# In each gather turn the dot, the diagonal and the row sum come first, the piece of other work second

## What was changed

In three loops, those of TensorE, ScalarE and VectorE, the call of `beside` moves from before the turn's own operation to behind it. No operation is added or removed, and the gathers' order on GpSimd stays.

```diff
@@ TensorE @@
                 for k in range(TOPK):
-                    beside(phase, k)
                     if phase >= 0:
                         accumulate(phase, k)
+                    beside(phase, k)
@@ VectorE @@
                 for k in range(TOPK):
+                    dot(phase + 1, k)
                     beside(phase, k)
-                    dot(phase + 1, k)
                 weights(phase + 1)
```

## The computation

```python
def peer_ffn(h, w_pq, peer_keys, peer_u, peer_v):
    q = (ht @ w_pq).reshape(T, PEER_HEADS, 2, PEER_HALF)
    sub = jnp.einsum('thpc,hpnc->thpn', q, peer_keys)
    s_top, i_top = lax.top_k(sub, PEER_TOPK)
    ...                                    # 16 x 16 candidates, the best 16 of them
    expert = jnp.take_along_axis(cand_i, pos, axis=-1)
    gate = jax.nn.softmax(best_s, axis=-1)
    def chunk(args):                       # 128 tokens
        xc, ec, gc = args
        u = jnp.take(peer_u, ec, axis=0)
        act = jax.nn.gelu(jnp.einsum('cd,ckd->ck', xc, u))
        vv = jnp.take(peer_v, ec, axis=0)
        return jnp.einsum('ck,ckd->cd', gc.astype(xc.dtype) * act, vv)
```

## The kernel as it stood

| what | value |
|---|---|
| median of three runs | 1662.07 us (1658.68 to 1663.0) |
| the profiled execution, its own time | 1651.35 us |
| its span in the profile | 1648.9 us |
| TensorE busy | 1408.3 us, 85% of the span |
| VectorE busy | 737.5 us, 45% |
| GpSimd busy | 560.1 us, 34% |
| ScalarE busy | 313.6 us, 19% |
| queue of the gathers | 293.63 MB, 46.5% of the 16 DMA engines' span |

### Profiler output for the unedited kernel

The page is one execution under the profiler, slowest core; times in us unless marked ns, Lnnn a source line. Parts: engine busy times, 40 slices in busy tenths (PEclk is TensorE's granted clock), DMA queues, the critical chain, the costliest instruction groups (busy, mean ns, idle before and its releaser), DMA issues.

```text
span 1648.9 us, 17770 instructions
## 1 busy us (share of the span) xinstructions
PE 1408.3 (85%) x6100; PEld 999.2 (61%) x6100; DVE 737.5 (45%) x1887; ACT 313.6 (19%) x829; POOL 560.1 (34%) x530
## 2 busy tenths in 40 slices
PE   7999998468987877767859777789999999999997
PEld 6867788234544533333424332258888888888876
DVE  4125424867655646666765665324343322110013
ACT  1131103312211121112201121124222221110002
POOL 0000000677677566677766777610000000000000
PEclk8899999689999999888989999999999999999999
DMA  9745543799999999999999999955333323443422
GB/s 395 296 166 191 223 164 125 263 373 374 346 392 408 391 383 409 375 374 367 367 390 350 363 368 363 360 217 189 128 121 133 127 89 126 150 145 133 151 102 72
DMA packets 115265, 431.25 MB, mean 262 GB/s; under 512 B 13056, under 2 KB 14976, under 8 KB 113280
## 3 DMA queue, kind: packets, MB, share of 16 engines
q0 software_dynamic: 75456, 293.63, 46.5%
q1 hardware_dynamic: 39744, 136.79, 22.9%
HBM read 429.33 MB, written 1.05 MB: 261 GB/s over the span
## 4 chain that ended last, share of the span: by engine, by line
PE 67%; issue 8%; another core or an unknown queue 6%; POOL 6%; DMA 6%; DVE 4%; ACT 3%; DVEq 0%; ACTq 0%; POOLq 0%
PE ps_M L829 18%; PE ps_T L632 9%; PE ps_T L633 8%; PE ps_M L390 7%; PE ps_M L910 7%; DMA ring<-in_peer_v,arena 4%; PE ps_M L841 4%; POOL ring L1078 3%; POOL arena L1065 3%; PE ps_M L610 2%; PE ps_M L400 2%; PE ps_M L582 2%; PE ps_S L411 1%; DVE tmp L1728 1%
## 5 line engine op out<-in xcount | busy, mean ns | idle before, releaser
L632 PE MATMUL ps_T<-ring,arena 128*128 128x512 f32 x512 | 287.1, 644 | 149.5 <-issue 64.5
L1065 POOL DMA_INDIRECT arena<-in_peer_u,arena x256 | 273.1, 1067 | 189.8 <-DVE arena L1717 87.7
L1078 POOL DMA_INDIRECT ring<-in_peer_v,arena x256 | 280.0, 1094 | 133.9 <-issue 63.9
L829 PE MATMUL ps_M<-hT,ring 128*128 128x256 f32 x1280 | 283.9, 381 | 8.2 <-DVE hT L1924 6.1
L633 PE MATMUL ps_T<-ring,arena 128*128 128x512 f32 x512 | 276.9, 624 | 0.0
L829 PEld LDWEIGHTS ps_M<-hT,ring 128*128 128x128 f32 x1280 | 242.0, 191 | 42.0 <-issue 10.0
L632 PEld LDWEIGHTS ps_T<-ring,arena 128*128 128x128 f32 x512 | 90.6, 200 | 272.5 <-issue 197.8
L1728 DVE SCALAR_TENSOR_TENSOR tmp<-arena,merged 128x1024 f32<-128x1024 f32 x128 | 156.5, 1223 | 116.7 <-DMA arena<-in_peer_u,arena 98.8
L1728 DVE SCALAR_TENSOR_TENSOR tmp<-arena 128x1024 f32<-128x1024 f32 x128 | 156.4, 1222 | 70.3 <-DMA arena<-in_peer_u,arena 54.1
L633 PEld LDWEIGHTS ps_T<-ring,arena 128*128 128x128 f32 x512 | 102.9, 201 | 133.5 <-issue 133.5
L390 PE MATMUL ps_M<-hT,ring 128*128 128x256 f32 x576 | 130.0, 386 | 1.3 <-ACT hT L1227 1.3
(11 more groups left out here) (270 smaller groups left out, 1213.7 us busy)
## 6 DMA issues: line engine op xcount, KB each, us to landing
ring<-in_w_in SPq DMA_DIRECT2D x102, 512.0 KB, 3.3
ring<-in_w_ff SPq DMA_DIRECT2D x64, 512.0 KB, 3.3
arena<-in_w_ada POOLq DMA_DIRECT2D x12, 2048.0 KB, 10.9
ring<-in_w_pq SPq DMA_DIRECT2D x32, 512.0 KB
ring<-in_w_out SPq DMA_DIRECT2D x24, 512.0 KB, 3.2
ring<-in_w_br SPq DMA_DIRECT2D x16, 384.0 KB, 3.2
arena<-in_peer_u,arena POOLq DMA_INDIRECT x256
ring<-in_peer_v,arena POOLq DMA_INDIRECT x256
```

Source lines behind the costliest of these rows:

```text
L632: low = mm(twin[:, 0:512], dg[:, n % 8, :], v_ring[n % VR][:, 0:512], start=first, stop=last)
L829: m = mm(ps[bank][:, 0:T], w[:, c, :], rhs, start=c == lo, stop=c == hi - 1)
L1065: pool.indirect_dma_start(u_ring[:, n % UR, :], None, A["peer_u"][0], bass.IndirectOffsetOnAxis(ap=expert[:, u % 3, k:k + 1], axis=0))\
L1078: pool.indirect_dma_start(v_ring[n % VR], None, A["peer_v"][0], bass.IndirectOffsetOnAxis(ap=expert[:, u % 3, k:k + 1], axis=0))\
```

## Timing with the edit

Slower: a run takes 0.68% more time than it did.

The changed kernel takes 1669.97 us (median of 42 runs, 1662.68 to 1684.08); the kernel before, run beside it, took 1660.16 us (42 runs, 1648.78 to 1672.48). The ratio is 1.0068, with a 95% interval of 1.0052 to 1.0085: slower by 0.68%, about 11 us (the two medians lie 9.8 us apart).

A forecast was written before the change was run, and what follows sets the result against it. Transfers were taken to set the pace. A loss of 1 to 2 us on the start and about 1 us on one or two later gates made 3 us in sum, giving 1665 us, with a range of 1650 to 1680.

The forecast's parts named there:

- What bounds the stretch: From 600 to 700 us transfers set the pace, at 395 GB/s; order matters only where GpSimd issues earlier or later.
- The main cause: The choice of experts, 3.2 us, ends one dot later; GpSimd may enter the next unit 1.2 to 2.6 us later.
- no change: Whole kernel: a time within 0.3% of the kernel before; chance 0.40.
- slower: Whole kernel: slower than the kernel before by over 0.3%; chance 0.32.
- The start: Start of the gathers, where nothing is in flight yet: a loss of 1 to 2 us.
- the later gates: GpSimd's entry into later units: a loss of about 1 us on one or two of them.
- a row sum comes last: In units outside the 3 waits (13.5 us together) where the gate showed, a row sum comes last.
- a few microseconds: At the units' gates: the gathers in flight cover a delay of this size.
- Pieces keep their order, stalls move: On TensorE, ScalarE and VectorE: pieces come one turn later against the gathers; stalls move from diagonal 6 to 7, not vanishing.
- The other side: Buffers of v and u free earlier: half of GpSimd's 53.2 us waits saved, half reaching the end, gives 1649 us.

## Looking back

### Why the prediction was right, and where it was too small

Dot 9 is the dot product of turn 9, counted from 0. A gate is the place ahead of each new unit where GpSimd must have that unit's indices, which VectorE's choice of experts writes.

**What bounds the stretch.** The prediction said that the transfers set the pace, so that the order matters only where GpSimd issues earlier or later. This held: the engines' busy times are unchanged (VectorE 737.5 and 738.5 us), while the rate over the part with the gathers fell from 371 to 364 GB/s. Around one gate it fell to 253 GB/s for 5 us before the change, and to 341 and then 147 GB/s for 5 us each after it.

**The main cause.** The prediction named it: the choice of experts ends a dot later, and GpSimd is let into the next unit later. GpSimd's waits for the written indices rose from 16.0 to 32.6 us up to unit 8 of 16, and the kernel lost about 11 us (1.0068, 1.0052 to 1.0085). Two runs show that the place of the choice decides. In the changed kernel, moving only the choice from turn 11 to turn 10, so that it follows dot 10 again, gave 0.9993 (0.9967 to 1.0019). In the kernel before, moving only the choice from turn 11 to turn 12 gave 1.0066 (1.0036 to 1.0097), the whole loss without any of the three loops changed.

**The size.** The forecast was 3 us more, 1665 us, with 0.40 for no change against 0.32 for slower; the measured loss was 11 us. The time itself came within 5 us of the forecast partly by luck: the kernel before ran at 1660.16 us beside the changed one, 1.9 us under the time that the forecast was added to. The sum was "1 to 2 us on the start, and about 1 us on one or two later gates". The start fits: its gate opened 0.95 us later than before, behind a first gather that started 0.74 us earlier, so 1.7 us were lost. The term that failed is that of the later gates: in the traced executions GpSimd came through the gate of unit 5 8.8 us later than before, through that of unit 8 9.8 us later. Three steps led there.

First, a gate was priced as one dot (1.2 to 2.6 us). But where GpSimd's last `u` gather waits for dot 9 to free the last of the six `u` buffers, all that VectorE does from there to the indices counts. The piece of turn 9 moved into that stretch too, and at the gate ahead of unit 6 it grew from 6.80 to 10.19 us.

Second, the gates that cost nothing before were left out, because "a row sum comes last" there. The trace before shows otherwise: ahead of unit 3 GpSimd waited 2.18 us for a row sum, but ahead of the ten others it went on after the 0.30 us that the trace also shows ahead of most of its other gathers (0.30 or 0.31 us ahead of 465 of 512). At all eleven the indices had been written 3.2 to 8.1 us before GpSimd was through with its last gather. After the change they came behind that gather at 11 of 15 units, where before it was 4, so gates that had been free began to hold.

Third, the gathers in flight were taken to cover "a few microseconds" everywhere. How long they cover differs by gate, and it decides the price. Ahead of unit 5 the wait grew from 4.17 to 8.05 us, and the rate, 409 GB/s behind it before, fell to 235. Ahead of unit 7 it grew from 4.37 to 7.15 us, and the rate stayed at 400 or more, so that growth cost no transfer. One gate could be read beforehand: ahead of unit 6 the wait was 4.92 us with a DMA share of 0.75 behind it, which leaves no cover.

**Pieces keep their order, stalls move.** The sums fit this. VectorE's idle time ahead of its pieces from 290 to 700 us was 65.2 us before and 66.1 us after. TensorE's waits for diagonals did grow, from 55.3 to 70.2 us, but they aren't what costs: with the choice at turn 10 in the old kernel they were 79.2 us at a ratio of 0.9978.

**The other side.** Buffers that come free ahead of the piece were to save half of GpSimd's waits for row sums and for what the trace calls "remote", 53.2 us together. From 330 to 1070 us these fell to 44.7 us, by 8.5 us, and the gate took more.

**What stays open.** The place of the choice decides over the loss, but its way there is shown only in part: of the 7.0 us that GpSimd fell back between the gates of units 4 and 5, at most 3.88 us are longer wait for indices, and 4 of the 13.9 us at unit 15 arise behind unit 8, where no wait is put down to the indices. With VectorE's order put back alone and the new order kept on TensorE and ScalarE, the kernel still lost 0.5% (1.0052, 1.0024 to 1.0080), although the waits for indices were down to 11.4 us. There VectorE's pieces stand a turn closer to the pieces that they wait for, VectorE idled 75.9 us ahead of them, and GpSimd's waits for `u` buffers were 40.3 us against 24.9 us. That is the likeliest reason, and VectorE's new order alone, the opposite shift, cost less (1.0026, 0.9993 to 1.0059); neither run isolates it. Against a cost of TensorE's and ScalarE's new order by itself speaks the changed kernel with the choice at turn 10, which has that order and no loss. Another way was not tried: GpSimd waits for the new indices ahead of a `v` gather that doesn't use them, and that wait could stand behind it. At the gate ahead of unit 6 in the changed kernel, the `v` gather, whose own indices had been written a unit earlier, was issued only after GpSimd's 9.25 us wait for the next unit's, while the gathers already issued ran on (412 GB/s from 574 to 579 us).

### What to carry to other kernels

When an engine that issues transfers waits at a gate, find the event that last let it run, and count all that the engine feeding the gate does from there to the signal; other work moved into that stretch lengthens it by its own length plus its waits (here from 6.80 to 10.19 us ahead of unit 6), and that took rate only where the transfers in flight were used up. Whether they are is read from the DMA rate behind each gate, not from the length of the wait: here 400 GB/s behind a wait of 7.15 us, but 235 GB/s behind one of 8.05 us. And ask of the gates that don't hold how much slack they have: a shift can use it up. In a schedule of turns, "own work first" is a shift of every piece by a turn: what other engines are released by should be placed by itself, not moved along. And when engines pass pieces to each other, moving one without the others changes the distances between their pieces; here the two kernels that did so lost 0.5% and, within the noise, 0.3%.

### What the runs showed of the hardware

After GpSimd had finished its last gather ahead of unit 6, the gathers under way kept the rate up for about 5 us before the change (410 GB/s from 570 to 575 us) and about 8 us after it (412 GB/s from 574 to 579 us, 400 from 578 to 583). Ahead of unit 7 after the change it went on without a break through a wait of 7.15 us, at 410, 409 and 400 GB/s in the three steps of 5 us from 635 to 650 us. Ahead of units 5 and 6 after the change, where the rate broke, the lowest step of 5 us came after the gate had opened or as it opened: 235 GB/s (share 0.66) from 526 to 531 us, and 147 GB/s (share 0.50) from 584 to 589 us. With VectorE's order put back alone, a piece of VectorE that waited 6.28 us held up the dot behind it, and GpSimd's gather of `u` started 0.27 us after that dot had ended.
